# Layer 0's projection and all output products in 512 columns, the weights of a block in two loads of four k

### What does this kernel compute?

```python
# layer 0: one projection, 1024 -> 1952 columns, then two kinds of attention
proj = h @ w_in
q_lat, kv_lat, k_pe, bq, bk, bv = jnp.split(proj, AB_SPLITS, axis=-1)
...
return merged @ w_out                 # 1024 -> 1024
# layer 1: (h @ w_in_c), attention over a band, then
return out.reshape(bn, sn, D_MODEL) @ w_out
# both layers, around the mixer
x = x + g_m * y
h = rms_norm(x, norm_ffn_g[l]) * (1.0 + sc_f) + sh_f
x = x + g_f * peer_ffn(h, peer_w_q[l], peer_sub_keys[l], peer_u[l], peer_v[l])
```

### What does the change do?

Products of layer 0's projection and of all outputs are computed in blocks of 512 columns (the first block of the projection has 416). A block's weights come as two loads of four k each; each load is multiplied for both tiles, and the sums of both tiles stay in two banks until the second load is through. Slots keep their size of 8 KB for a partition. Layer 1's projection stays as it was.

```diff
@@ Ahead @@
-        self.cuts = [0, COLS, OFF_BQ] + [OFF_BQ + n * COLS for n in range(1, 7)]
-        self.n_chunks = len(self.cuts) - 1
+        self.used = st.sem("ahead_used")
+        self.n_chunks = 2 * len(AB_BLOCKS)
...
-    def load(self, pool, n):
+    def load(self, pool, c):
         w = self.ins["w_in_ab"][0].rearrange("(k p) n -> p k n", p=P)
-        lo, hi = self.cuts[n:n + 2]
-        if n >= 2:
-            pool.wait_ge(self.filled, 2 * (n - 1))
-        pool.dma_start(self.b.ahead_slots[n % 2][:, :, 0:hi - lo], w[:, :, lo:hi]).then_inc(self.landed[n % 2], 16)
+        n, upper = divmod(c, 2)
+        lo, hi = AB_BLOCKS[n]
+        if c >= 2:
+            if upper:
+                pool.wait_ge(self.filled, 2 * n)
+            else:
+                pool.wait_ge(self.used, n)
+        pool.dma_start(self.slot(c), w[:, upper * KD // 2:(upper + 1) * KD // 2, lo:hi]).then_inc(self.landed[c % 2], 16)
...
+def wide_part(nc, b, kit, w, blocks, reader, evacuate, beside=None):
+    s_filled, s_used, s_emptied, s_dve_step = kit.wide
...
+    def sp_program(sp):
+        for c in range(n_loads):
+            n, upper = divmod(c, 2)
+            lo, hi = blocks[n]
+            if c >= SLOTS:
+                n_old, upper_old = divmod(c - SLOTS, 2)
+                if upper_old:
+                    sp.wait_ge(s_filled, filled0 + 2 * n_old + 2)
+                else:
+                    sp.wait_ge(s_used, used0 + n_old + 1)
+            sp.dma_start(slot(c), w[:, upper * deep:(upper + 1) * deep, lo:hi]).then_inc(kit.landed[c % SLOTS], 16)
+            if beside is not None:
+                beside.load(sp, c + 1)
...
+    def pe_program(pe):
+        for c in range(n_loads):
+            n, upper = divmod(c, 2)
+            lo, hi = blocks[n]
+            pe.wait_ge(kit.landed[c % SLOTS], there[c])
+            for i in range(2):
+                g = 2 * n + i
+                if not upper and g >= 6:
+                    pe.wait_ge(s_emptied, filled0 + g - 5)
+                for j in range(deep):
+                    last = nc.tensor.matmul(b.bank[2 + g % 6][:, 0:hi - lo], b.hTh[:, upper * deep + j, i * P:(i + 1) * P],
+                                            slot(c)[:, j, :], start=(upper == 0 and j == 0), stop=(upper == 1 and j == deep - 1))
...
+    def reader_program(eng):
+        steps = kit.steps(eng, s_dve_step) if reader == "dve" else None
+        yield
+        for c in range(n_loads):
+            n, upper = divmod(c, 2)
+            for i in range(2):
+                if upper:
+                    g = 2 * n + i
+                    eng.wait_ge(s_filled, filled0 + g + 1)
+                    evacuate(eng, steps, n, i, b.bank[2 + g % 6]).then_inc(s_emptied, 1)
+                yield
...
+    cost = [4.0 * (blocks[c // 2][1] - blocks[c // 2][0]) / 2400 * deep for c in range(n_loads) for _ in range(2)]
...
+AB_BLOCKS = [(0, OFF_BQ)] + [(OFF_BQ + n * BANK, OFF_BQ + (n + 1) * BANK) for n in range(3)]
...
@@ output_part @@
-    n_chunks = D // COLS
-    chunks = [[(b.slot[n % SLOTS], w[:, :, n * COLS:(n + 1) * COLS])] for n in range(n_chunks)]
-    groups = [(n, [(b.hTh[:, k, i * P:(i + 1) * P], b.slot[n % SLOTS][:, k, :]) for k in range(KD)], COLS)
-              for n in range(n_chunks) for i in range(2)]
...
+    blocks = [(n * BANK, (n + 1) * BANK) for n in range(D // BANK)]
+
+    def evacuate(dve, steps, n, i, bank):
+        cols = slice(n * BANK, (n + 1) * BANK)
         tmp = b.h[:, tiles[i], cols]
-        steps.mark(eng.tensor_tensor(tmp, bank, b.mod[:, 2, cols], ALU.mult))
+        steps.mark(dve.tensor_tensor(tmp, bank[:, :], b.mod[:, 2, cols], ALU.mult))
         steps.settle()
-        return eng.tensor_tensor(b.x[:, tiles[i], cols], b.x[:, tiles[i], cols], tmp, ALU.add)
-
-    return product_part(nc, b, kit, chunks, groups, ["dve"] * len(groups), evacuate, early=True)
+        return dve.tensor_tensor(b.x[:, tiles[i], cols], b.x[:, tiles[i], cols], tmp, ALU.add)
+
+    return wide_part(nc, b, kit, w, blocks, "dve", evacuate)
```

More of the change, by code:

```diff
@@ L64 @@
 LEAD = 8
-AHEAD = 2
 FIRST_SS = (0, 1, 30, 31)
@@ L434, in __init__, with slot @@
         self.landed = [st.sem(f"ahead_landed{i}") for i in range(2)]
-        self.cuts = [0, COLS, OFF_BQ] + [OFF_BQ + n * COLS for n in range(1, 7)]
-        self.n_chunks = len(self.cuts) - 1
+        self.used = st.sem("ahead_used")
+        self.n_chunks = 2 * len(AB_BLOCKS)
         self.tiles = half_tiles(1)
-    def load(self, pool, n):
+    def slot(self, c):
+        lo, hi = AB_BLOCKS[c // 2]
+        return self.b.ahead_slots[c % 2][:, 0:KD // 2 * (hi - lo)].rearrange("p (k n) -> p k n", k=KD // 2)
+    def load(self, pool, c):
         w = self.ins["w_in_ab"][0].rearrange("(k p) n -> p k n", p=P)
-        lo, hi = self.cuts[n:n + 2]
-        if n >= 2:
-            pool.wait_ge(self.filled, 2 * (n - 1))
-        pool.dma_start(self.b.ahead_slots[n % 2][:, :, 0:hi - lo], w[:, :, lo:hi]).then_inc(self.landed[n % 2], 16)
+        n, upper = divmod(c, 2)
[6 more added lines that the diff above has]
+        pool.dma_start(self.slot(c), w[:, upper * KD // 2:(upper + 1) * KD // 2, lo:hi]).then_inc(self.landed[c % 2], 16)
     def normalise(self, dve):
@@ L481, in project @@
         pe.wait_ge(self.copied, 4)
-        for n in range(self.n_chunks):
-            cols = self.cuts[n + 1] - self.cuts[n]
-            pe.wait_ge(self.landed[n % 2], 16 * (n // 2 + 1))
+        for c in range(self.n_chunks):
+            n, upper = divmod(c, 2)
+            cols = AB_BLOCKS[n][1] - AB_BLOCKS[n][0]
+            pe.wait_ge(self.landed[c % 2], 16 * (c // 2 + 1))
             for i in range(2):
[L486 to L492, removed]
+                if n > 0 and not upper:
+                    pe.wait_ge(self.emptied, 2 * n - 1 + i)
+                for j in range(KD // 2):
+                    last = self.nc.tensor.matmul(b.bank[i][:, 0:cols], b.hT_ahead[:, upper * KD // 2 + j, i * P:(i + 1) * P],
+                                                 self.slot(c)[:, j, :], start=(upper == 0 and j == 0),
+                                                 stop=(upper == 1 and j == KD // 2 - 1))
+                    if j == KD // 2 - 1 and upper:
@@ L493, in project @@
                         last.then_inc(self.filled, 1)
-                    if k % AHEAD == AHEAD - 1:
-                        yield
+                    elif j == KD // 2 - 1 and i == 1:
+                        last.then_inc(self.used, 1)
+                    yield
     def empty(self, act):
         b = self.b
[L499 to L514, removed]
+        for c in range(self.n_chunks):
+            n, upper = divmod(c, 2)
+            for i in range(2):
+                for _ in range(KD // 2):
+                    yield
+                if upper:
+                    act.wait_ge(self.filled, 2 * n + i + 1)
+                    projected(b, 1, n, i, act, b.bank[i]).then_inc(self.emptied, 1)
@@ L584, in __init__ @@
         self.product = st.sems(f"{name}_product", "filled", "act_emptied", "dve_emptied", "dve_step")
+        self.wide = st.sems(f"{name}_wide", "filled", "used", "emptied", "dve_step")
+        self.wide_groups = 0
         self.products, self.emptied = 0, {"act": 0, "dve": 0}
@@ L734, in product_part, with slot, dve_beside @@
     return Part(cost + [1], pe_program, reader("act"), reader("dve"), sp_program, early)
+def wide_part(nc, b, kit, w, blocks, reader, evacuate, beside=None):
+    s_filled, s_used, s_emptied, s_dve_step = kit.wide
+    filled0, used0 = kit.wide_groups, kit.wide_groups // 2
+    kit.wide_groups += 2 * len(blocks)
+    deep = KD // 2
+    n_loads = 2 * len(blocks)
+    there = [kit.land(c % SLOTS, 1) for c in range(n_loads)]
+    def slot(c):
+        lo, hi = blocks[c // 2]
+        return b.slot_all[c % SLOTS][:, 0:deep * (hi - lo)].rearrange("p (k n) -> p k n", k=deep)
+    def sp_program(sp):
[11 more added lines that the diff above has]
+                beside.load(sp, c + 1)
+        for _ in range(2 * n_loads + 1):
+            yield
+    def pe_program(pe):
+        for c in range(n_loads):
+            n, upper = divmod(c, 2)
+            lo, hi = blocks[n]
[7 more added lines that the diff above has]
+                                            slot(c)[:, j, :], start=(upper == 0 and j == 0), stop=(upper == 1 and j == deep - 1))
+                if upper:
+                    last.then_inc(s_filled, 1)
+                elif i == 1:
+                    last.then_inc(s_used, 1)
+                yield
+        yield
+    def reader_program(eng):
+        steps = kit.steps(eng, s_dve_step) if reader == "dve" else None
+        yield
+        for c in range(n_loads):
+            n, upper = divmod(c, 2)
+            for i in range(2):
+                if upper:
+                    g = 2 * n + i
+                    eng.wait_ge(s_filled, filled0 + g + 1)
+                    evacuate(eng, steps, n, i, b.bank[2 + g % 6]).then_inc(s_emptied, 1)
+                yield
```

(41 more changed lines are left out.)

### What did one profiled run look like?

How to read it: one execution, slowest core, us unless ns; L and a number is a source line. 1 busy time by engine, 2 the same in 40 slices (tenths; PEclk the granted TensorE clock), 3 DMA queues, 4 the chain that set the end, 5 groups by cost and what they waited for, 6 DMA issues and landing times. The chain is left out here.

```text
span 3330.7 us, 29036 instructions
## 1 busy us (share of the span) xinstructions
PE 2658.0 (80%) x8188; PEld 1476.4 (44%) x8188; DVE 2424.1 (73%) x5581; ACT 1185.6 (36%) x3370; POOL 1233.4 (37%) x1085
## 2 busy tenths in 40 slices
PE   5798788768868888788768888788868899777776
PEld 4575544334445443365445444365445444322322
DVE  7775788788877788756976888746967878754544
ACT  1141233358822333313822333314842223323222
POOL 0110245344444445333334444434333345433332
PEclk9899899988788999888778999988768999999999
DMA  8782799999999999999999999999999999999997
GB/s 320 271 288 92 276 420 409 364 360 346 351 381 414 384 421 412 418 386 369 377 374 418 395 421 414 413 376 366 375 357 379 412 402 412 417 422 404 421 421 324
DMA packets 266714, 1247.23 MB, mean 374 GB/s; under 512 B 20117, under 2 KB 106533, under 8 KB 135351
## 3 DMA queue, kind: packets, MB, share of 16 engines
q0 software_dynamic: 156064, 1106.97, 82.2%
q1 hardware_dynamic: 110482, 138.36, 11.6%
q10 hardware_dynamic: 8, 0.06, 0.0%
HBM read 1243.18 MB, written 7.36 MB: 375 GB/s over the span
## 5 line engine op out<-in xcount | busy, mean ns | idle before, releaser
L1554 PE MATMUL psum<-space 128*128 128x512 f32 x3192 | 1618.2, 646 | 411.3 <-ACT space L1598 365.6
L1688 POOL DMA_INDIRECT space<-in_peer_uv,expert x1024 | 1200.6, 1172 | 1833.2 <-PE psum L1554 1170.3
L1629 DVE CUSTOM_DVE_ANT_0 space<-space,h 128x1024 f32<-128x1024 f32 x1024 | 1246.6, 1222 | 655.3 <-DMA space<-in_peer_uv,expert 630.2
L1554 PEld LDWEIGHTS psum<-space 128*128 128x128 f32 x3192 | 618.3, 203 | 1166.0 <-issue 573.9
L1587 ACT ACTIVATE space<-space 128x2 f32<-128x2 f32 x512 | 103.9, 203 | 1492.8 <-DVE space L1629 1482.3
L713 PE MATMUL psum<-space 128*128 128x256 f32 (+2 forms) x1584 | 388.0, 403 | 69.8 <-DMA space<-in_w_in_c 33.1
L713 PEld LDWEIGHTS psum<-space 128*128 128x128 f32 x1584 | 315.2, 202 | 161.2 <-issue 55.0
L1598 ACT ACTIVATE space<-ident,space 128x128 f32<-128x128 f32 x798 | 278.1, 387 | 1.7 <-PE psum L1554 0.2
L1231 PE MATMUL psum<-space 128*128 128x256 f32 x1024 | 263.1, 386 | 13.8 <-DVEq L574 5.3
L1231 PEld LDWEIGHTS psum<-space 128*128 128x128 f32 x1024 | 198.7, 195 | 139.5 <-issue 105.5
L1590 ACT ACTIVATE space<-space,gate 128x1 f32<-128x1 f32 x1024 | 245.6, 287 | 16.8
(11 more groups left out here) (181 smaller groups left out, 1821.9 us busy)
## 6 DMA issues: line engine op xcount, KB each, us to landing
space<-in_peer_w_q SPq DMA_DIRECT2D x32, 1024.0 KB
space<-in_ada_w SPq DMA_DIRECT2D x12, 2048.0 KB, 15.7
space<-in_ada_w POOLq DMA_DIRECT2D x24, 1024.0 KB, 5.6
space<-in_w_in_c SPq DMA_DIRECT2D x24, 1024.0 KB
space<-in_peer_uv,expert POOLq DMA_INDIRECT x1024
space<-in_w_out_ab SPq DMA_DIRECT2D x8, 1024.0 KB
space<-skewed SPq DMA_DIRECT2D x32, 256.0 KB
space<-in_w_out_c SPq DMA_DIRECT2D x8, 1024.0 KB
```

The lines of the kernel that those rows point to most:

```text
L1554: last = nc.tensor.matmul(b.bank[part][:, :], b.diag2[:, n % DIAGS, :], b.pairs[:, p % PAIRS, 1, part * BANK:(part + 1) * BANK], start=(p ...
L1629: dve.tensor_tensor_reduce(out=row, in0=row, in1=b.h[:, tile(q), :], scale=1.0, scalar=0.0, op0=ALU.mult, op1=ALU.add, accum_out=b.dots2[: ...
L1688: pool.indirect_dma_start(out=b.pair_rows[q % PAIRS], out_offset=None, in_=ins["peer_uv"], in_offset=bass.IndirectOffsetOnAxis(ap=b.expert ...
```

### How long did it take before?

| what | value |
|---|---|
| time, median of 3 runs | 3326.74 us (3324.68 to 3326.94) |
| profiled execution, its own time | 3332.64 us |
| span of the profiled execution | 3330.7 us |
| PE busy | 2658.0 us (80%) |
| DVE busy | 2424.1 us (73%) |
| ACT busy | 1185.6 us (36%) |
| POOL busy | 1233.4 us (37%) |
| moved | 1247.23 MB, mean 374 GB/s |
| DVE (L1629) waiting for gathered rows, from 343 us on | 630.2 us |
| 256-column evacuations of the outputs (L1174) | 32, from 301.1 us to 2524.9 us |

### What did the forecast say?

The prediction saw only the transfer side able to move, with TensorE gaining nothing and VectorE waiting 630 us for gathered rows. Its terms, -2 - 2 + 0.5 - 0.5, made about -4 us: 3323 us, range 3312 to 3331.

### What happened to the run time?

Run time stayed within half a per cent, down by 0.29%.

The kernel after takes 3320.95 us (median of 20 runs, 3308.9 to 3330.94), the one before 3327.2 us (20 runs, 3317.64 to 3345.32). The ratio is 0.9971, with a 95% interval of 0.9958 to 0.9984: faster by 0.29%, about 10 us.

The account below looks back on a forecast made before the run.

Parts of the forecast that it names:

- TensorE gains nothing from 512 columns: Projection and output products: eight 512-column matmul records take about 3.4 us plus the same tail, against sixteen in 3.72 us; no gain.
- the transfer side: Layer 0's projection and the outputs: weight packets grow from 1 KB to 2 KB; terms of -2 us and -2 us.
- 8 ns a packet: DMA queues: estimated fixed cost per packet, from a line through 281 ns at 7.1 KB and 56 ns at 1.25 KB.
- about 2 us of the end: Three outputs beside the gathers: 6,100 packets saved, 3 us, of which perhaps 2 us counts.
- the 630 us in which VectorE waits for gathered rows: VectorE beside the gathers: waits there in all but not everywhere, so perhaps 2 of 3 us saved counts.
- The 2 us forecast from faster weights in the first projection: Layer 0's input projection in the lead-in: about 4,000 packets saved, 2 us over 16 engines.
- The half microsecond for the last wide evacuation of the lead-in: End of the lead-in's output: one VectorE evacuation of 512 columns adds about 0.5 us.
- some 1 us for fewer instructions of VectorE beside the gathers: Outputs beside the gathers: fewer VectorE instructions give back some 1 us, entered in the sum as -0.5 us.
- The fear that bunched evacuations delay the gathers by 3 us at each output: Three outputs beside gathers: wider banks, later evacuations delay freed gather buffers, giving 3335 us; slower by over 0.2%: chance 0.11.

### Why the time came out below the prediction's 3323 us, and what held

The kernel became faster by 0.29% (ratio 0.9971, 0.9958 to 0.9984), some 10 us. The main cause is that the weights of layer 1's output product arrive sooner in competition with the expert gathers, because their packets are 2 KB instead of 1 KB. In both halves of layer 1 TensorE reached that product before its weights were there. From the first load's issue to the first matmul it took 24.7 and 22.3 us before and 18.7 and 16.4 us after, and in the first half the weights had then been there for 3.2 us. TensorE stood 20.7 us for these weights before and 12.0 us after, and VectorE, which evacuates the product in between its work on gathered rows, stood 31.9 us for it before and 11.6 us after. While both stand, no buffer of the gathers' ring comes free and the transfers fall off: in the 80 us from the first load's issue the DMA engines moved 375 and 358 GB/s before and 400 and 372 GB/s after, 3.1 MB more, an estimated 8 us at 400 GB/s.

With the change kept and only these packets put back to 1 KB the kernel took 0.9996 of the time before (0.9982 to 1.001). With these packets cut to 512 bytes it took 1.0014 (0.9996 to 1.0033), clear of the change's interval. With nothing but the loads changed, and matmuls and evacuations as narrow as before, it took 0.9957 (0.9941 to 0.9973).

The forecast of 3323 us lies 2 us from the median of 3320.95 us, and part of that is luck. A gain of 4 us was forecast, 0.11%, and 0.29% came; half of the 4 us was put where nothing was gained, and "faster by over 0.2%" had a chance of 0.32 against 0.57 for less than that either way.

Point by point:

- That TensorE gains nothing from 512 columns held. A tick of the output took 3.72 us before and 3.70 us after, with half the weight loads; and the run with new loads but narrow matmuls kept the gain.
- That the transfer side is what moves held, but one step of it failed: the prediction took the worth of a larger packet from its fixed cost, a line through the mean times of two queues, 8 ns a packet, which made 3 us of engine time beside the gathers and about 2 us of the end. The 8 ns are right: in the records of the traces the median packet takes 46 ns for 1 KB and 84 ns for 2 KB, so two small ones cost 8 ns more than one large one. They are not what the time is made of. While two queues compete, a queue with larger packets gets more of the engines' time: in the same 15 us of layer 0's second output 1.04 MB of weights came before and 1.84 MB after, at 1.42 and 1.50 packets for each one of the gathers' queue, and in the wait of layer 1's second half the weights' part rose from 15.6% to 26.0%. This term was left out, and it was worth an estimated 8 of the 10 us (0.9971 against 0.9996 with the packets put back), where the prediction had put 2.
- The prediction took the 630 us in which VectorE waits for gathered rows as the place where transfers count. That sum did not even fall (630.2 us before, 646.5 us after). The wait that counted was another and was in sight: TensorE waiting 20.7 us for output weights in two waits, 13.2 us the longer, and VectorE 12.07 and 12.34 us for the product behind them. A gather then waited 14.76 and 13.09 us for a ring buffer; after the change none waited over 5.37 us in the first half and 7.44 us in the second, and with the packets put back to 1 KB one waited 9.31 and one 10.35 us.
- The 2 us forecast from faster weights in the first projection failed to show: its last modulation chunk came 0.37 us earlier. Up to 120 us all weights came in one queue and the gathers' queue carried nothing, so there was no share to win; why the cost of 4,096 packets less did not show either stays open.
- The half microsecond for the last wide evacuation of the lead-in was right: it takes 0.27 us more for each of its two steps. It also starts 0.55 us later, since TensorE's tick before it does, and all in all the gather stage begins 1.0 us later. Of some 1 us for fewer instructions of VectorE beside the gathers the sum took half; VectorE's busy time fell by 0.8 us.
- The fear that bunched evacuations delay the gathers by 3 us at each output did not come true: at the second output of layer 0, where TensorE stood 1.3 us for weights before and not at all after, nothing is lost, and at layer 1's outputs VectorE waits less for the product than before.

A rule that bears on this stands in the Trainium skill, "DMA: Bandwidth & Descriptors", section "Queues, rings and completion order": each DMA engine goes round between the queues that have work, and switches at the end of a packet. The trace agrees where layer 0's second output is loaded, with turns by count and not by bytes (1.42 and 1.50 to one), but elsewhere not strictly: while layer 1's output weights were loaded they got 2.0 and 2.6 packets of the profile to one with 512 bytes, 1.1 to 1.5 with 1 KB and 0.8 to 1.1 with 2 KB. What the profile counts as a packet need not be what that page calls one.

What stays open: layer 1's output alone gave 0.9981 with wide matmuls and 0.9957 with narrow ones. The intervals overlap, and no run tells chance from a real difference. With the new form of the product but 1 KB packets VectorE waited 23.7 us for it, between the 31.9 us before and the 11.6 us after; the ratio of 0.9996 doesn't say whether this alone is worth anything. And layer 1's projection, whose loads stayed as they were, still holds TensorE up for 28.8 us (33.1 before); no run gave it larger packets. The granted clock is no rival that the traces support: it was 0.904 before and 0.912 after, but 0.907 in the shortest trace, 3312.0 us, with the new loads alone.

### What carries over to other kernels?

Where strided loads run beside a stream of large packets, look at the size of their packets: larger ones brought a larger share of the transfer rate here, and this can be worth much more than the packets' own cost. The packet is the contiguous row only on the queue of these loads; the same rows loaded through GpSimd's queue went in packets of some 3.9 KB before and after. It pays only where an engine waits for the load, so look first for the wait by name of the tensor; here 20.7 us of it in a profile of 3,330 us were enough for a gain of about 10 us, while the new loads of layer 0, three times as many bytes and two thirds of them in larger packets, show little in the trace. An in-order engine that waits for weights, and the one that waits for its product, also hold up what they do for another stream, and the loss then shows as gathers that start late.

### What did the runs show of the hardware?

- Two DMA queues in competition: beside 8 KB gather packets the output weights of layer 1 came at 50 to 59 GB/s with 512-byte packets, 55 to 69 with 1 KB and 70 to 92 with 2 KB, and those of layer 0's second half at 69 with 1 KB and 123 with 2 KB.
- The packets of loads that GpSimd issued held several rows: the projection's rows of 1 KB went in 4 KB packets, before and after. The weight loads that SyncE issued went in packets of one row.
- The median packet took 27 ns for 512 bytes, 46 ns for 1 KB, 84 ns for 2 KB and 309 ns for 8 KB.
- Runs of the kernel before spread from 3319.92 to 3346.18 us over 35 runs, 0.8%. With 10 to 12 runs of a kernel against 35 the interval of a ratio was 0.3% to 0.4% wide.
